# Sample caches, states and histories passed in the layout that the products use, and the transposes of the sample group left out

### What does this kernel compute?

```python
h = rmsnorm(x); u_pool, z_pool, z_ssd, xbc, dt_raw, q, z_att, gates = split(h @ w_in)
# A: causal pooling, windows 2/4/8/16, over 15 rows of history (state_pool) and u_pool
new_pool = concat(state_pool, u_pool)[:, -15:]
# B: causal convolution of width 4 over 3 rows of history (state_conv) and xbc, then the scan
new_conv = concat(state_conv, xbc)[:, -3:]
y_off   = einsum('bcqgn,bcgrpn,bcqgr->bcqgrp', C, h0, exp(acs))       # h0 = state_ssm
h_new   = h0 * exp(acs[:, -1]) + einsum('bckgn,bckgr,bckgrp->bcgrpn', B, decay_out, x * dt)
# C: 4-head attention into the 256 cached rows of each sample sequence
s = einsum('blhd,bmhd->bhlm', q, cache_k) * 256 ** -0.5
y_att = einsum('bhlm,bmhd->blhd', softmax(s), cache_v) * silu(z_att)
x_out = x + (sum of gated branches @ their output weights) @ w_out
```

### Which lines change?

The host hands the sample group's inputs over in other layouts, and takes some outputs in other layouts. Of the work on the chip this is what differs:

- Cached keys come with the head dimension on partitions, so each K slab is used in the score products as it lies. The 256 transposes and the 32 ScalarE copies out of PSUM go. A sequence's score products now free its slab; before, its transposes did.
- Keys and values come as one run of 4096 elements for each partition of a slab; before, four runs of 1024.
- The state comes with its 128 state columns on partitions. A unit is then one run of 512 elements (2 KB) on each partition, where it was four runs of 128 (512 B), on load and on store. Its 4 transposes and the ScalarE copy of their result go, and its 4 update products of 128 columns become one of 512 with the operands exchanged. The scale by the decay has the decay of each head broadcast over 64 columns, from a table of 128 columns.
- Convolution and pooling histories come transposed and padded: 24 and 16 small transposes of TensorE go. A matmul with a matrix of ones replaces the 16 small products and the VectorE steps that made the decay table.
- Ten of the 18 rides had a second product, with the sample tokens as rows, to write the new convolution and pooling rows. Those products, their ScalarE copies and their stores go (the last 3 rows of each sequence for the convolution, all 8 for the pooling). The first product's result, which went to an internal tensor, is now an output, and the host takes the rows from it.

```diff
@@ -384,8 +379,8 @@
...
                 e.wait_ge(*filled(*slab_end.get(slab_list[n - NSLAB][0], ())))
             if key[0] in ("K", "V"):
-                e.dma(slabs[n % NSLAB].a(0, [1024, 4], [1, 1024]), bass.AP((ck_d if key[0] == "K" else cv_d).h, index * 512 * 1024,
-                      [[1024, 128], [128 * 1024, 4], [1, 1024]])).then_inc(*mark("slab%d_in" % (n % NSLAB), *key, by=16))
+                e.dma(slabs[n % NSLAB].a(0), (ck_d if key[0] == "K" else cv_d).a(index * 128 * 4096, [1, 4096])).then_inc(
+                    *mark("slab%d_in" % (n % NSLAB), *key, by=16))
             else:
                 src, row = wcat_d, index
@@ -2051,14 +2034,6 @@
...
-        tm = ride_tm(name)
-        if tm:
-            key = ("rt", name)
-            b, room = claim(MMR, *key)
-            e.wait_ge(*room)
-            for k in range(8):
-                i = e.mm(pf[b].a(0, [1, tm[1]]), hTs.a(k * 128, [1, 128]), slab_of(sk).a(k * 512 + tm[0], [1, tm[1]]), k == 0, k == 7)
-            i.then_inc(*full(*key))
         slab_end[sk] = key
@@ -2082,49 +2057,23 @@
...
     def sp_ride(e, name):
         e.wait_ge(*freed("rf", name))
         src, done = STG[STG_OF[name]]
         e.dma(spx(name, 0, 512), src.a(0, [1, 512])).then_inc(*mark(done, name, by=16))
-        if ride_tm(name):
-            e.wait_ge(*freed("rt", name))
-        src = rows_of(name).h
-        done = "rowsX_out" if name in ("X0", "X1") else "rows_out"
-        if name[:2] == "QU":
-            g = int(name[2])
-            for t8 in range(8):
-                e.dma(bass.AP(pool_s_d.h, (7 + t8) * 1024 + g * 256, [[15 * 1024, 16], [1, 256]]),
-                      bass.AP(src, t8 * 512, [[8 * 512, 16], [1, 256]])).then_inc(*mark(done, name, by=16))
-        elif ride_tm(name):
-
-            b24 = CONV[CONV_SLAB.index(name) * 4]
-            w = 512 if name[0] == "X" else 256
-            for j3 in range(3):
-                e.dma(bass.AP(conv_s_d.h, j3 * 3072 + b24 * 128, [[3 * 3072, 16], [512, 512 // w], [1, w]]),
-                      bass.AP(src, (5 + j3) * 512, [[8 * 512, 16], [w, 512 // w], [1, w]])).then_inc(*mark(done, name, by=16))
 
@@ -2247,42 +2191,20 @@
...
         return (name, n // 2), n % 2 * 2048
 
-    def pe_sK(e, n):
-        if n < 16:
+    def pe_sK(e, m):
+        key = ("ks", m)
+        b, room = claim(PX, *key)
+        e.wait_ge(*room)
+        sk, o = cache_at("K", m)
+        e.wait_ge(*slab_at(sk))
+        e.wait_ge(*at("s_qT"))
+        for h in range(4):
             for mc in range(2):
-                key = ("Kt", n, mc)
-                b, room = claim((3, 4, 5, 6), *key)
-                e.wait_ge(*room)
-                sk, o = cache_at("K", n)
-                e.wait_ge(*slab_at(sk))
-                for i8 in range(8):
-                    i = e.tr(pb[b].a(i8 * 128, [1, 128]), slab_of(sk).a(o + mc * 1024 + i8 * 128, [1, 128]), ident_b.a(0))
-                i.then_inc(*full(*key))
-                slab_end[sk] = key
-        if n >= 1:
-            m = n - 1
-            key = ("ks", m)
-            b, room = claim((7,), *key)
-            e.wait_ge(*room)
-            for mc in range(2):
-                e.wait_ge(*freed("Kt", m, mc))
-            e.wait_ge(*at("s_qT"))
-            for h in range(4):
-                for mc in range(2):
-                    for dc in range(2):
-                        i = e.mm(pf[b].a((h * 2 + mc) * 8, [1, 8]), sm.kT[m % 2].a((h * 2 + dc) * 256 + mc * 128, [1, 128]), sm.qT.a((h * 2 + dc) * 128 + m * 8, [1, 8]),
-                                 h + mc + dc == 0, dc == 1, shared=True)
-            i.then_inc(*full(*key))
-
-    def act_sK(e, n):
-        if n == 0:
-            arena_free(e, 1)
-        for mc in range(2):
-            key = ("Kt", n, mc)
-            if n >= 2:
-                e.wait_ge(*filled("ks", n - 2))
-            e.wait_ge(*filled(*key))
-            e.act(sm.kT[n % 2].a(mc * 128, [256, 8], [1, 128]), pb[bd.of(*key)].a(0, [128, 8], [1, 128]), AF.Copy).then_inc(*free(*key))
+                for dc in range(2):
+                    i = e.mm(pf[b].a((h * 2 + mc) * 8, [1, 8]), slab_of(sk).a(o + (h * 2 + dc) * 256 + mc * 128, [1, 128]), sm.qT.a((h * 2 + dc) * 128 + m * 8, [1, 8]),
+                             h + mc + dc == 0, dc == 1, shared=True)
+        i.then_inc(*full(*key))
+        slab_end[sk] = key
 
@@ -2353,28 +2275,9 @@
...
 
-    def sp_s_stc(e, e8):
-        if e8 == 0:
-            arena_free(e, 0)
-        else:
-            e.wait_ge(*filled("stct", e8 - 1))
-        e.dma(sm.stc.a(0, [1, 1024], np_=48), bass.AP(stc_d.h, e8 * 1024, [[3072, 48], [1, 1024]])).then_inc(*mark("stc_in", e8, by=16))
-
-    def pe_s_stc(e, e8):
...
-        key = ("stct", e8)
-        b, room = claim(TX, *key)
-        e.wait_ge(*room)
-        e.wait_ge(*at("stc_in", e8))
-        for i8 in range(8):
-            i = e.tr(pf[b].a(i8 * 48, [1, 48]), sm.stc.a(i8 * 128, [1, 128], np_=48), ident_f.a(0, [1, 48], np_=48))
-        i.then_inc(*full(*key))
-
...
+        arena_free(e, 0)
+        e.dma(sm.chs.a(0), stc_d.a(0)).then_inc(*mark("stc_in", by=16))
 
@@ -2445,20 +2352,24 @@
...
         key = ("scum",)
         e.wait_ge(*filled(*key))
-        e.act(secd.a(0), pf[bd.of(*key)].a(0, [1, 64]), AF.Exp, scale=-1.0)
-
-        e.wait_ge(*at("ysq", 0, 15))
-        e.act(sm.et.a(0, np_=96), pf[bd.of(*key)].a(135, [8, 16], np_=96), AF.Exp, scale=-1.0).then_inc(*free(*key))
+        e.act(secd.a(0), pf[bd.of(*key)].a(0, [1, 64]), AF.Exp, scale=-1.0).then_inc(*free(*key))
+        key = ("scd",)
+        e.wait_ge(*filled(*key))
+        e.act(sm.cdB.a(0), pf[bd.of(*key)].a(0), AF.Exp, scale=-1.0).then_inc(*free(*key))
@@ -2693,8 +2578,7 @@
...
     def state_at(h, n):
-        g, bq = divmod(n, 16)
-        return bass.AP(h, (bq * 2048 + g * 512) * 128, [[128, 128], [128 * 128, 4], [1, 128]])
+        return bass.AP(h, n * 512, [[32768, 128], [1, 512]])
 
     def h_ring(n):
@@ -2713,18 +2597,18 @@
...
         e.wait_ge(*freed("hs", n))
-        e.dma(state_at(ssm_s_d.h, n), sm.h0n[h_of(n)].a(0, [128, 4], [1, 128])).then_inc(*mark("h%d_out" % h_of(n), n, by=16))
...
         e.wait_ge(*at("h%d_in" % h_of(n), n))
         if n >= 2:
...
 
@@ -2738,49 +2622,29 @@
...
         e.wait_ge(*at("grp%d_in" % (g % 2), g))
         e.wait_ge(*at("h0b", n))
-        h = sm.h0n[h_of(n)].a(0, [128, 4], [1, 128])
-        e.tt(h, h, sm.cdg[g % 2].a(bq, [16, 4], [0, 128]), ALU.mult).then_inc(*mark("s_mul", n))
+        h = sm.h0n[h_of(n)].a(0, [64, 8], [1, 64])
+        e.tt(h, h, sm.cdg[g % 2].a(bq * 8, [1, 8], [0, 64]), ALU.mult).then_inc(*mark("s_mul", n))
 
     def pe_sS(e, n):
         g, bq = divmod(n, 16)
-        key = ("h0t", n)
-        b, room = claim(TX, *key)
-        e.wait_ge(*room)
-        e.wait_ge(*at("h0b", n))
-        for i4 in range(4):
-            i = e.tr(pb[b].a(i4 * 128, [1, 128]), sm.h0b[n % 2].a(i4 * 128, [1, 128]), ident_b.a(0))
-        i.then_inc(*full(*key))
         key = ("hs", n)
         b, room = claim((5, 6), *key)
         e.wait_ge(*room)
         e.wait_ge(*at("grp%d_in" % (g % 2), g))
         e.wait_ge(*at("s_Bm", g, bq // 4))
-        for r4 in range(4):
-            i = e.mm(pf[b].a(r4 * 128, [1, 128]), sm.xdg[g % 2].a(r4 * 128, [1, 128]), sm.Bm[bq // 4 % 2].a(bq % 4 * 128, [1, 128]), True, True)
-        i.then_inc(*full(*key))
-        if bq:
-            pe_sS_y(e, n - 1)
-        if bq == 15:
-            pe_sS_y(e, n)
-
-    def pe_sS_y(e, n):
-        g, bq = divmod(n, 16)
+        e.mm(pf[b].a(0), sm.Bm[bq // 4 % 2].a(bq % 4 * 128, [1, 128]), sm.xdg[g % 2].a(0), True, True).then_inc(*full(*key))
         key = ("syo", g)
         if bq == 0:
-            b, room = claim((7,), *key)
+            b, room = claim((7, 4), *key)
             e.wait_ge(*room)
         b = bd.of(*key)
-        e.wait_ge(*freed("h0t", n))
+        e.wait_ge(*at("h0b", n))
         for r4 in range(4):
-            i = e.mm(pf[b].a(r4 * 128 + bq * 8, [1, 8]), sm.h0T[n % 2].a(r4 * 128, [1, 128]), sm.Cg[g % 2].a(bq * 8, [1, 8]), bq + r4 == 0, True, shared=True)
+            i = e.mm(pf[b].a(r4 * 128 + bq * 8, [1, 8]), sm.h0b[n % 2].a(r4 * 128, [1, 128]), sm.Cg[g % 2].a(bq * 8, [1, 8]), bq + r4 == 0, True, shared=True)
         i.then_inc(*(full(*key) if bq == 15 else mark("s_y", n)))
 
-    def act_sS(e, n):
-        key = ("h0t", n)
-        if n >= 2:
-            e.wait_ge(*(filled("syo", (n - 2) // 16) if (n - 2) % 16 == 15 else at("s_y", n - 2)))
-        e.wait_ge(*filled(*key))
-        e.act(sm.h0T[n % 2].a(0), pb[bd.of(*key)].a(0, [1, 512]), AF.Copy).then_inc(*free(*key))
@@ -2881,30 +2747,18 @@
...
-        for half in range(2):
-            key = ("spt", g, half)
-            b, room = claim(PX, *key)
-            e.wait_ge(*room)
-            e.wait_ge(*at("r_in", "r"))
-            c0 = (g * 2 + half) * 128
-            e.tr(pf[b].a(0, [1, 128]), sm.r0.a(c0, [1, 128]), ident_f.a(0))
```

(119 more changed lines are left out.)

97 lines of the change are left out of this document (26 added, 71 removed).

### What did one profiled run look like?

The page is one execution under the profiler, slowest core; times in us unless marked ns, Lnnn a source line. Parts: engine busy times, 40 slices in busy tenths (PEclk is TensorE's granted clock), DMA queues, the critical chain, the costliest instruction groups (busy, mean ns, idle before and its releaser), DMA issues.

```text
span 1850.5 us, 32424 instructions; the slowest of 8 cores (1821.5 to 1850.5 us)
## 1 busy us (share of the span) xinstructions
PE 1485.9 (80%) x10050; PEld 781.5 (42%) x10050; DVE 1023.5 (55%) x1650; ACT 863.7 (47%) x1665; POOL 541.3 (29%) x748
## 2 busy tenths in 40 slices
PE   2889889777788788768678878977688888888886
PEld 1445455433334444444233444434344444445544
DVE  4456765463477577412236777743347767745343
ACT  3555665342156566444025666633335656643421
POOL 3122334211423134310112323443312313444311
PEclk9899999888799899889888999988898989999988
DMA  9597978863289779477987444367866454458865
GB/s 188 107 173 125 153 136 137 175 160 123 71 191 147 128 121 166 115 152 175 205 212 142 81 92 92 92 184 208 225 174 157 97 92 92 103 148 234 254 187 194
DMA packets 129814, 277.79 MB, mean 150 GB/s; under 512 B 14560, under 2 KB 87584, under 8 KB 110432
## 3 DMA queue, kind: packets, MB, share of 16 engines
q0 software_dynamic: 32320, 187.25, 51.9%
q1 hardware_dynamic: 97328, 88.47, 15.8%
HBM read 359.71 MB, written 55.02 MB: 224 GB/s over the span
## 4 chain that ended last, share of the span: by engine, by line
PE 46%; DMA 20%; DVE 11%; issue 11%; ACT 7%; SPq 2%; POOL 2%; DVEq 1%; ACTq 0%; POOLq 0%
PE psb L102 38%; PE psb L101 5%; DMA slab<-wcat 4%; PE psb L105 4%; DMA ssm_s<-s_h0n 4%; DVE cacc L130 3%; DMA slab<-cv 3%; DMA slab<-ck 2%; SPq L152 2%; DMA slab<-wb 2%; DMA s_h0n<-sts 1%; DVE t L120 1%; ACT E L117 1%; ACT p L117 1%; DVE hst L120 1%
## 5 line engine op out<-in xcount | busy, mean ns | idle before, releaser
L102 PE MATMUL psb<-hT,slab 128*128 128x512 bf16 x2560 | 615.9, 393 | 28.1 <-DVE CBm L120 12.8
L102 PEld LDWEIGHTS psb<-hT,slab 128*128 128x128 bf16 x2560 | 252.3, 101 | 330.3 <-issue 72.9
L130 DVE SCALAR_TENSOR_TENSOR cacc<-cext,cwT,cacc 128x512 f32<-128x512 f32 x288 | 231.7, 812 | 29.3 <-ACT cext L117 8.7
L120 POOL TENSOR_TENSOR xdd<-xdt,ecd 128x512 bf16<-128x512 bf16 x64 | 69.0, 1079 | 375.4 <-DVE xdt L120 253.4
L102 PE MATMUL psb<-slab,hT 128*128 128x512 bf16 x512 | 131.0, 407 | 30.0 <-DMA slab<-wcat 19.5
L130 DVE SCALAR_TENSOR_TENSOR MT<-E,CBm 128x512 bf16<-128x512 f32 x128 | 102.4, 811 | 92.5 <-ACT E L117 90.9
L117 ACT ACTIVATE gt<-psb 128x512 f32<-128x512 f32 x96 | 56.5, 597 | 204.2 <-PE psb L102 204.2
L102 PE MATMUL psb<-ysT,slab 128*128 128x512 bf16 x512 | 122.1, 398 | 5.5 <-DMA slab<-wb 5.5
L117 ACT ACTIVATE cacc<-psb,cbT,cwT 128x512 f32<-128x512 f32 x96 | 74.9, 780 | 82.2 <-PE psb L102 76.0
L120 DVE TENSOR_TENSOR s_h0n<-s_h0n,psb 128x512 f32<-128x512 f32 x64 | 42.7, 683 | 113.9 <-POOL s_h0n L120 60.8
L120 POOL TENSOR_TENSOR s_h0n<-s_h0n,s_cdg 128x512 f32<-128x512 f32 x64 | 67.8, 1067 | 105.3 <-ACT s_h0b L117 101.2
(11 more groups left out here) (329 smaller groups left out, 2801.4 us busy)
## 6 DMA issues: line engine op xcount, KB each, us to landing
slab<-wcat POOLq DMA_DIRECT2D x84, 1024.0 KB, 13.3
slab<-wb POOLq DMA_DIRECT2D x62, 1024.0 KB, 7.9
wb<-wcat POOLq DMA_DIRECT2D x16, 1024.0 KB, 15.8
s_h0n<-sts SPq DMA_DIRECT2D x64, 256.0 KB, 5.9
ssm_s<-s_h0n SPq DMA_DIRECT2D x64, 256.0 KB, 6.2
xt<-xp SPq DMA_DIRECT2D x22, 512.0 KB, 7.4
slab<-ck POOLq DMA_DIRECT2D x8, 1024.0 KB, 13.9
slab<-cv POOLq DMA_DIRECT2D x8, 1024.0 KB, 14.9
```

Source lines behind the costliest of these rows:

```text
L102: return self.e.matmul(out, lhsT=lhsT, rhs=rhs, start=start, stop=stop)
L120: return Dry() if self.e is None else self.e.tensor_tensor(out=out, in0=in0, in1=in1, op=op)
L130: return Dry() if self.e is None else self.e.scalar_tensor_tensor(out=out, in0=in0, scalar=scalar, in1=in1, op0=op0, op1=op1)
```

### What were the times without the change?

| | |
|---|---|
| time, median of 3 runs | 1854.64 us (1848.42, 1854.64, 1903.54) |
| span of the profiled execution (slowest core, core 3) | 1850.5 us |
| spans of the eight cores in it | 1821.5 to 1850.5 us |
| mean granted TensorE clock, by core | 0.926 to 0.936 |
| PE busy | 1485.9 us, 80% of the span |
| DVE busy | 1023.5 us, 55% |
| ACT busy | 863.7 us, 47% |
| POOL busy | 541.3 us, 29% |
| chain that ended last: PE, DMA, DVE, issue, ACT | 46%, 20%, 11%, 11%, 7% of the span |
| HBM read and written | 359.71 MB and 55.02 MB |

### Did it help?

Run time went down by 3.4%.

| | before | after |
|---|---|---|
| time, median | 1851.53 us (4 runs, 1845.75 to 1903.54) | 1783.72 us (4 runs, 1780.81 to 1785.77) |
| ratio, 95% interval | | 0.966 (0.962 to 0.971) |
| span of the profiled execution | 1850.5 us | 1782.6 us |
| granted clock, by core | 0.926 to 0.936 | 0.922 to 0.930 |
| TensorE busy, slowest core | 1485.9 us | 1421.4 us |

The spans and busy times are those of the slowest core, core 3 before and core 0 after. The run of 1903.54 us is a slow one, and ratios are taken without slow runs.

A forecast was written before the change was run, and what follows sets the result against it. TensorE, busy 80% of the span with DMA waits between, was taken to bound the kernel where the change acts. Rides with small pieces 20, keys 12 and states 58 us sum to 90 us, 1765 us; predicted 1768 us, range 1730 to 1812 us.

The forecast's parts named there:

- the 58 forecast: State stages: 38 us of TensorE products and 20 us of its wait before the state transposes would go.
- the small pieces of tile 0: Small transposes and decay products: their removal may give 5 us of TensorE time.
- The rides: Rides, TensorE busy 250 of 280 us: dropped wide (11.3 us) and narrow (4.2 us) products, with small pieces, give about 20 us.
- Keys, 12 us: Key and value stage, chain half DMA: transposes (12.6 us) and ScalarE copies (3 us) go, bytes stay; 12 us counted.
- 38 us of products: State stages: transposes busy 26.0 us go and updates save 12 us, nothing lost on exchanged operands.
- 20 us of wait: State stages: 2 KB runs shorten load and store, turning buffers round faster; 20 us of TensorE's 40.7 us wait goes.
- The way to the other side: Rides and states: DMA (share 0.83, 0.74) takes freed time as slab waits; some 20 us remain, 1835 us; within 2%: 0.10.
- the 12 us forecast for one wide product in place of four narrow ones: State updates: 27.1 us in 256 products become 64 of 512 columns at 0.236 us, 15.1 us together; 12 us go.

### Why was the prediction nearly right, and where its sum was wrong?

The forecast was 1768 us, 87 us less than before, with a range of 1730 to 1812 us. Measured were 1783.72 us, 68 us less. The direction, the mechanism in the rides and in the key stage, and the range held. The sum did not: the state stages gave 17.5 us of the 58 forecast, and the small pieces of tile 0 gave 18 us where 5 were forecast. That the total came so near is in part luck, as the second error covered a third of the first.

**The main cause of the gain** is TensorE's own work taken out of stages in which the path runs through its queue. On the mean of the eight cores its busy time fell by 57.2 us (1473.3 to 1416.1) and the span by 64.3 us, while its idle time in the merge stages, where the sample work is woven in, moved little (40.8 to 37.7 us in tile 0, 48.7 to 48.5 us in tile 1, 40.6 to 39.3 us in tile 2). By part: the rides' second products, taken out alone, shortened the stretch of the rides by 14.8 us, with TensorE busy 13.4 us less in it; the new layout of keys and values alone, which leaves out the keys' transposes with their copies and lengthens the slabs' DMA runs, shortened the key stage by 17.4 us, with TensorE busy 15.1 us less; undoing the state part alone cost 20 us (15.6 us in its stretches); the rest, some 18 us, lies in tile 0.

**A loss that no term had: the end of the program.** From VectorE's last operation to the end the kernel before takes 3.0 us and the changed kernel 7.8 us, on every core, because the closing drain of GpSimd, which issues the slab loads, takes 9.59 us in place of 3.87. It is 9.59 us in every kernel with the new layout of keys and values, also in the one that changes nothing else, and 3.87 us in every kernel without it. So 4.8 us of the gain are given back there. Why is open.

**The rides (products of the sample rows with weight slabs that are loaded anyway), about 20 us forecast with the small pieces: right for the products.** 48 wide products at 0.236 us and 4.2 us of narrow ones made 15.5 us, and the stretch lost 16.2 us with the whole change. The group was read at its busy time per product, and long rows of wide products give back about that.

**The small pieces of tile 0, 5 us: too small.** The merge of tile 0 lost 12.7 us and the stretch after it 5.3 us, of which 3.5 us are a wait of TensorE for VectorE's pooling sums (3.6 to 0.1 us, mean of eight cores). TensorE's waits in that merge before and after, core 3:

```profile
PE psb L105 <- DMA s_stc<-stc: 8.6, 1, 8.6
PE psb L105 <- DVE s_pext L133: 6.9, 1, 6.9
PE psb L102 <- ACT rb L117: 6.5, 1, 6.5
PE psb L105 <- DVE s_ypool L130: 4.0, 1, 4.0
PE psb L105 <- DVE s_cdN L133: 3.3, 1, 3.3
```

```profile
PE psb L106 <- DVE gtmp L134: 21.3, 2, 10.8
PE psb L106 <- ACT rb L121: 6.3, 1, 6.3
```

Four waits of the small transposes and decay products, 22.8 us, went, and 21.3 us of waiting for VectorE's merge work came instead (2.1 us before). TensorE's busy time in this merge fell from 128.45 to 118.20 us. Some 7 us of that are the small products themselves (2.4 us of 48 x 48, 4.1 us of histories, 0.6 us of decays), against 1.0 us for the matmul with ones. Two groups of weight products were also busy 5.8 us less, with means of 438 to 421 and 481 to 425 ns, at a granted clock of 0.86 and 0.87 in this stage. What put VectorE behind there was not taken apart, and no run has the small pieces alone.

**Keys, 12 us: right.** The merge of tile 1 lost 15.3 us. Sixteen transposes take 0.90 us when they queue, so 256 take 14 us (core 3, before, from the start of the first line to that of the second), and the waits for ScalarE's copies (2.2 us on core 3) went too. That the slabs hold half the chain there did not matter: they still hold it, for no more time than before. No run kept the transposes apart from the longer runs of the slabs. TensorE's busy time fell by 15.1 of the 17.4 us in that kernel, so the direct effect of the runs there is small.

```profile
785.99 1.06 PE L105 MATMUL psb<-ident_b,slab 128*128 128x128 bf16 x16
786.89 0.55 PE L101 MATMUL psb<-s_qT,s_kT 128*128 128x8 bf16 x16
```

**The states, 38 us of products and 20 us of wait: the step that failed.** Both terms were mis-sized.
- The products were priced at their groups' busy time, 26.0 us of transposes and 12 us of updates. Start to start, a unit's four transposes take 0.22 us, and four updates of 128 columns take 0.23 us where one of 512 takes 0.22. The exchanged operands give nothing, and 64 units save 15 us at most. The Trainium skill, in "TensorE: Matmul & The Clock Gate", section "Back-to-back issue gap", gives for an isolated product a gap of the columns over 2.4 plus 2.5 ns, which is 56 ns for 128 columns and 216 ns for 512, and for a sustained stream of weight loads and products about 81 and 131 ns. The queued products here agree with the first pair and not with the second: 0.22 us for four of 128, 0.22 us for one of 512, and 216 ns from one to the next where 32 of 512 follow each other.
- With the state layout and products as in the change but runs of 512 B, the kernel took 1803.0 us; with the state part undone wholly, 1809.7 us. So products and copies together gave 7 to 8 us, half of what they could. This rests on one profiled execution: kernels with the same state part differ by up to 5 us in these stages, so the share of the products is 4 to 10 us. TensorE stands 40 us in the merge of tile 2 as before, only at other products: the waits for a state's cast stayed (23.8 to 24.7 us on the mean of the cores) and those for GpSimd's masked B rose from 5.9 to 11.1 us.
- The wait was to shrink by 20 us with longer runs. Before, 512 B packets took 29 ns, and after, 2048 B packets took 103 ns: 57 and 50 ns per KB, 12% less per byte and not 75% less. The Trainium skill, in "DMA: Bandwidth & Descriptors", section "Specifications", puts the smallest transfer at line rate at 512 B; with 57 and 50 ns per KB on either side this case agrees nearly. Longer runs, with the order in DRAM that goes with them, gave 8 us in the state stretches and 13 us by the ratios, whose intervals reach down to nothing.
- In the last stretch a part was given back. Up to the 17th of the 24 gates of tile 3 (ScalarE's reads of the gate values out of PSUM) the change had won 8.9 us there. From that gate to the end it lost 5.8 us: the longer closing drain cost 4.8 us, the waits for the last states' casts rose by 3.6 us (2.8 to 6.4 us, mean of eight cores), and shorter work made up for the rest.

**The way to the other side, that DMA takes the time back and 20 us remain: it did not happen.** The DMA share of the rides went from 0.83 to 0.84 (core 3), and the slab waits in the merge of tile 1 fell from 40.6 to 33.9 us (mean of eight cores); a wait of 9.5 us for the sample queries came up there instead.

**A theory of the study that fell.** In the kernel before, the chain through the states (core 3, 1200 to 1360 us) is over one third "ssm_s<-s_h0n", the landing of a store before the next load into its buffer, so it seemed that this wait hid the products:

```profile
by line: DMA ssm_s<-s_h0n 37.4%; PE psb L102 21.5%; DMA s_h0n<-sts 10.7%; SPq L152 9.2%; DMA s_cdg<-scd 5.6%; issue 4.4%; PE psb L105 1.4%; POOL s_Bm L120 1.3%; PE psb L101 1.2%; DVE t L120 0.9%; DVE s_h0n L120 0.9%; ACT s_h0T L117 0.7%; AC
```

Without 50 of the 64 stores the kernel before became faster by 16 us and the changed one by 19 us, and the distance between them stayed, 65 us for 63. Wait and traffic of the stores together cost both about the same.

What stays open is which of the other links in a state unit (the load, ScalarE's cast in its place in ScalarE's list, GpSimd's scale and masked B) takes the rest. Neither a longer ring of buffers nor another order of the transfer queue was tried.

### What carries over to other kernels?

Price products that are taken out of a queue by the distance from one start to the next in the timeline. A group's busy time adds a tail of about 0.17 us to each small burst, which the next product overlaps: 26.0 us of transposes were 14 us, and the 12 us forecast for one wide product in place of four narrow ones were nothing. Where TensorE stands idle in the same stage for another engine, expect the idle time to move to the next product that needs the same data, and to stay: in the merge of tile 2 it was 40.6 us before and 39.3 us after.

### What did the runs show of the hardware?

- The state queue's packets of 512 B took 29 ns and those of 2048 B 103 ns. With 95744 packets for the same 88.14 MB the queue took 16.5% of the span, with 46592 packets 15.5%.
- Keys and values, whose packets went from 2048 B (200 ns) to 8192 B (packets of that size took 627 ns), landed in 13.1 and 13.2 us for each slab, from 14.2 and 14.9 (mean of the cores' medians).
- The drain that closes GpSimd's list took 3.87 us on every core of each kernel with the old layout of keys and values, and 9.59 us on every core of each kernel with the new one.
- Taking 13 MB of stores, and the waits for their landing, out of the state stages shortened them by 22 us in either kernel (308 to 286 us, and 325 to 303 us), with 16 and 19 us for the whole kernel.
